# Split operands for output jobs 4 to 7 of the first layer's retention mixer

## The diff under test

Output jobs 4 to 7 use `t_form`. Their eight chunks are split as other weights are, and the four heads of `y` are split too: ScalarE writes the rounded part (`head_hi`), VectorE the rest (`head_lo`). The residual of jobs 4 to 7 adds two halves of a bank. The three weight slots borrowed for the value stage stay in use up to the first of these chunks. The order of loads is written out: D and S are direct and split output chunks, F and U the up projection's direct chunks (0 to 3) and its next six. `split_by` says up to which chunk the weights are split ahead of each residual: four of the six U chunks now, all six before.

```diff
...
 def direct(chunk):
-    return chunk[0] in ("w_o", "ple_w0", "gate0", "ple_w1", "swa_kv", "swa_o", "gate1") or (chunk[0] == "up0" and chunk[1] < FIRST)
+    if chunk[0] == "w_o":
+        return chunk[1] < 2 * FIRST_O
+    return chunk[0] in ("ple_w0", "gate0", "ple_w1", "swa_kv", "swa_o", "gate1") or (chunk[0] == "up0" and chunk[1] < FIRST)
+
+
+EARLY = 6
+OUT_ORDER = "DDDSDSS" "SDD" "DDSSSSUUUFFFFUUU"
 def chunk_plan():
...
         if pair == 0:
             plan += [("w_v", m) for m in range(2 * DV_T)]
     plan += [("w_v", 2 * DV_T + m) for m in range(2 * DV_T)]
-    outs = [("w_o", 2 * m + c) for c in range(2) for m in range(FIRST_O)] + [("w_o", c) for c in range(2 * FIRST_O, 2 * KT)]
-    early = W_SLOTS + 3
-    for i, chunk in enumerate(outs):
-        plan.append(chunk)
-        n = i - (2 * KT - 1 - 2 * (early - 1))
-        if n >= 0 and n % 2 == 0:
-            plan.append(("up0", FIRST + n // 2))
-    plan += [("up0", m) for m in range(FIRST)]
+    outs = iter([("w_o", 2 * m + c) for c in range(2) for m in range(FIRST_O)])
+    split_outs = iter([("w_o", c) for c in range(2 * FIRST_O, 2 * KT)])
+    ups, first_ups = iter([("up0", m) for m in range(FIRST, FIRST + EARLY)]), iter([("up0", m) for m in range(FIRST)])
+    kinds = {"D": outs, "S": split_outs, "U": ups, "F": first_ups}
+    plan += [next(kinds[kind]) for kind in OUT_ORDER]
     plan += [("ple_w0", c) for c in range(2)]
-    plan += [("up0", m) for m in range(FIRST + early, FF_T)]
+    plan += [("up0", m) for m in range(FIRST + EARLY, FF_T)]
     plan += [("down0", c) for c in range(4 * KT)]
     plan += [("gate0", m) for m in range(KT)]
     plan += [("swa_kv", c) for c in range(2)]
...
         return NTH["w_v", job[1] * DV_T + i]
     if name == "down0":
         return NTH["down0", 4 * i + 3]
+    if name == "o":
+        return NTH["w_o", 2 * i + 1]
     if name in ("swa_q", "up1"):
         return NTH[name, 4 * i + 3]
     return NTH[name, i]
...
 V_FIRST, V_LAST, UP_FIRST = NTH["w_v", 0], NTH["w_v", RET_HEADS * DV_T - 1], NTH["up0", FIRST]
+OUT_FIRST, OUT_LAST = NTH["w_o", 2 * FIRST_O], NTH["w_o", 2 * KT - 1]
 W_SINCE = {n: slot for slot, n in enumerate(
-    [V_FIRST - KT + 2, V_FIRST - KT + 3, V_FIRST + 2] + [UP_FIRST + W_SLOTS + i for i in range(3)], W_SLOTS)}
+    [V_FIRST - KT + 2, V_FIRST - KT + 3, V_FIRST + 2, OUT_LAST - 1, OUT_LAST, UP_FIRST], W_SLOTS)}
 assert len(W_SINCE) == W_MORE
 W_SPIN, W_TURNS, W_MASKS = list(W_SINCE)[3:]
 W_GATES = [V_FIRST - KT - 1, V_FIRST - KT - 1, V_FIRST - 1, None, None, None]
 W_BORROWED = range(W_SLOTS, W_SLOTS + 3)
-W_PLACE = slot_plan(len(WEIGHTS), W_SLOTS, dict.fromkeys(W_SINCE, 1), dict.fromkeys(W_BORROWED, V_LAST - W_SLOTS - 2),
+W_PLACE = slot_plan(len(WEIGHTS), W_SLOTS, dict.fromkeys(W_SINCE, 1), dict.fromkeys(W_BORROWED, OUT_FIRST),
                     dict(zip(W_SINCE, W_GATES)))
-assert max(n for n, (s, _) in enumerate(W_PLACE) if s in W_BORROWED) <= V_LAST
+assert max(n for n, (s, _) in enumerate(W_PLACE) if s in W_BORROWED) <= OUT_LAST
 OUT_SINCE = CHUNKS.index(("w_o", 0))
 LATE_SINCE = OUT_SINCE + RAW_SLOTS + RAW_OUT
 X_LAST = CHUNKS.index(("x_feat", KT - 1))
...
 RAW_PLACE = slot_plan(len(CHUNKS), RAW_SLOTS,
                       {0: RAW_FIRST, OUT_SINCE: RAW_OUT, LATE_SINCE: RAW_LATE, PARTS_SINCE: RAW_WIDE + len(RAW_PARTS), RAW_SINCE: RAW_MORE},
                       dict.fromkeys(FIRST_SLOTS, X_LAST - RAW_SLOTS - RAW_FIRST + 1)
-                      | dict.fromkeys(OUT_SLOTS, CHUNKS.index(("w_o", 2 * KT - 1)) - RAW_SLOTS - RAW_OUT)
+                      | dict.fromkeys(OUT_SLOTS, CHUNKS.index(("w_o", 2 * KT - 3)))
                       | dict.fromkeys(LATE_SLOTS, CHUNKS.index(("up0", 3 * FIRST)))
                       | dict.fromkeys(PARTS_SLOTS, PARTS_UNTIL) | dict.fromkeys(WIDE_SLOTS, 0))
 assert max(n for n, (s, _) in enumerate(RAW_PLACE) if s in FIRST_SLOTS) <= X_LAST
-assert max(n for n, (s, _) in enumerate(RAW_PLACE) if s in OUT_SLOTS) <= CHUNKS.index(("up0", FIRST - 1))
+assert all(CHUNKS[n][0] == "w_o" or direct(CHUNKS[n]) for n, (s, _) in enumerate(RAW_PLACE) if s in OUT_SLOTS)
 assert max(n for n, (s, _) in enumerate(RAW_PLACE) if s in WIDE_SLOTS) <= IN_STREAM[NTH["swa_q", 3]]
 assert max(n for n, (s, _) in enumerate(RAW_PLACE) if s in LATE_SLOTS) < CHUNKS.index(("up0", FF_T - KT))
...
         kt_, vt = far("kt", 5 * D, [P, WIN]), far("vt", 5 * D + WIN, [P, WIN])
         vn = far("vn", 5 * D + 2 * WIN, [P, 2, P])
         relu0 = far("relu0", 5 * D, [P, 4, WIN])
+        y_split = [far("y_split0", RET_HEADS * DV_T * WIN, [P, 2 * DV_T, 2, WIN], F32R),
+                   wide("y_split1", RAW_OUT * CHW, [P, 2 * DV_T, 2, WIN], F32R)]
         wl_split = wide("wl_split", 15 * D, [P, CHW], F32R)
         wh += [wh_window, wh_split, wh_far, wh_spin, wh_turns, wh_masks]
...
         o_sq, o_sq_last, o_stat, head_moments, head_var, head_sd, head_ready = (
             sem(n) for n in ("o_sq", "o_sq_last", "o_stat", "head_moments", "head_var", "head_sd", "head_ready"))
         y_done, y_done_last = sem("y_done"), sem("y_done_last")
+        y_hi, y_lo = sem("y_hi"), sem("y_lo")
         xp_done, xp_sq = sem("xp_done"), sem("xp_sq")
         ln_sums, ln_var, ln_sd, ln_rstd, ln_z, x_hi, x_res, x_lo = (
             sem(n) for n in ("ln_sums", "ln_var", "ln_sd", "ln_rstd", "ln_z", "x_hi", "x_res", "x_lo"))
...
             return CHUNK if t == JT - 1 else 0
+        def head_split(h, part):
+
+            return y_split[h // 2][:, h % 2 * DV_T:(h % 2 + 1) * DV_T, part, :]
+
         def head_sums(h):
             return (sums, sums_last)[h % 2]
...
                 return src, xs[:, 0, CHUNKS[n][1], part], xs[:, 1, CHUNKS[n][1], part]
             s = W_PLACE[IN_STREAM.index(n)][0]
             return src, wh[s][:, part], wl[s][:, part]
+
+        def split_by(m):
+
+            return (OUT_FIRST + 4, OUT_FIRST + 4, OUT_FIRST + 4, OUT_LAST - 1, UP_FIRST, UP_FIRST + 1, UP_FIRST + 2, UP_FIRST + 3)[m]
         def free(job):
             return bank_free[PLACE[job][0]]
...
             d_form([("o", m) for m in range(FIRST_O)], 2, lambda k: y[:, k, :], ready=y_ready, order=o_order,
                    between={2 * KT: lambda: head_mean(RET_HEADS - 1)})
             for m in range(FIRST_O, KT):
-                d_form([("o", m)], 2, lambda k: y[:, k, :])
+                t_form([("o", m)], 2, lambda k: y_split[k // (2 * DV_T)][:, k % (2 * DV_T), :, :],
+                       ready=(lambda k: pe.wait_ge(y_lo, k // DV_T + 1)) if m == FIRST_O else None)
             part = [None]
...
                 mixes(1, t)
                 if t % 2 == 0 and t < 3:
                     head_moments_of(t // 2)
+            def head_hi(h):
+
+                if h == RET_HEADS - 1:
+                    act.wait_ge(y_done_last, DV_T)
+                else:
+                    act.wait_ge(y_done, h + 1)
+                act.activation(head_split(h, 0), y[:, h * DV_T:(h + 1) * DV_T, :], ACT.Copy).then_inc(y_hi, 1)
+
             for h in range(2, 4):
                 for m in range(DV_T):
                     value(h, m)
+                    if h == 2 and m % 2 == 0:
+                        head_hi(m // 2)
                     if (h, m) == (3, 1):
                         head_moments_of(2)
+            head_hi(2)
+            split(OUT_FIRST + 1)
             head_moments_of(3)
             def root_of(n):
...
                 act.wait_ge(unscaled_out, m + 1)
                 act.activation(relu0[:, m, :], summed[:, m, :], ACT.Relu, scale=-1.0, bias=columns[:, m, 1:2]).then_inc(unscaled_relu, 1)
+            split(split_by(0) - 1)
+            head_hi(RET_HEADS - 1)
+            split(split_by(0))
             for m in range(1, KT):
                 squared(0, m - 1)
-                split(UP_FIRST + min(m, W_SLOTS + 3) - 1)
+                split(split_by(m))
             squared(0, KT - 1)
             root_of(0)
             normed_hi()
...
                     head_mean(1)
                 if t == 4:
                     head_normed(1)
+            def head_lo(h):
+
+                dv.wait_ge(y_hi, h + 1)
+                dv.tensor_tensor(head_split(h, 1), y[:, h * DV_T:(h + 1) * DV_T, :], head_split(h, 0).bitcast(F32),
+                                 ALU.subtract).then_inc(y_lo, 1)
+
             for h in range(2, 4):
                 for m in range(DV_T):
                     value(h, m)
+                    if h == 2 and m % 2 == 1:
+                        head_lo(m // 2)
                     if (h, m) == (3, 1):
                         head_mean(2)
                     if (h, m) == (3, 2):
                         head_normed(2)
+            head_lo(2)
+            split(OUT_FIRST + 1)
             head_mean(RET_HEADS - 1)
             dv.memset(average[:], 1.0 / D).then_inc(const_set, 1)
...
                 at_ = (RET_HEADS - 1) * DV_T + m
                 dv.tensor_tensor(y[:, at_, :], zlast[:, m, :], sg[:, at_, :], ALU.mult).then_inc(y_done_last, 1)
+            head_lo(RET_HEADS - 1)
```

(8 more changed lines are left out.)

## What the kernel has to compute

```python
def retention_mixer(x, w_in, gn_g, w_out):          # layer 0
    ...                                             # q, k, v, g = x @ w_in; rotary; 4 heads of 512
    o = (o_intra + o_cross...).reshape(B, S, RET_HEADS, RET_DV)
    y = jax.nn.silu(g) * head_layer_norm(o, gn_g)   # (1024, 2048)
    return y.astype(x.dtype) @ w_out                # (2048, 1024): the output jobs

# for each of the two layers
x = layer_norm(alpha * x + h, ln_mix_g[i], ln_mix_b[i])
x = layer_norm(alpha * x + sq_relu_mlp(x, mlp_w1[i], mlp_w2[i]), ln_ffn_g[i], ln_ffn_b[i])
x = x + jax.nn.sigmoid(x @ ple_w_gate[i]) * (p[i] @ ple_w_proj[i])
```

## Where the time went without the edit

| | before |
|---|---|
| time, median of 3 runs | 661.88 us (660.87 to 662.6) |
| profiled execution: time, span of the slowest core | 660.62 us, 658.8 us |
| TensorE busy | 651.3 us (99%) |
| VectorE busy | 443.9 us (67%) |
| ScalarE busy | 323.7 us (49%) |
| DMA | 143.19 MB, mean 217 GB/s |
| weight splits, ScalarE (L1217) and VectorE (L1574) | 111 each, mean 1055 ns and 1256 ns |

### Its profile

How to read it: one execution, slowest core, us unless ns; L and a number is a source line. 1 busy time by engine, 2 the same in 40 slices (tenths; PEclk the granted TensorE clock), 3 DMA queues, 4 the chain that set the end, 5 groups by cost and what they waited for, 6 DMA issues and landing times.

```text
span 658.8 us, 10059 instructions; the slowest of 8 cores (656.6 to 658.8 us)
## 1 busy us (share of the span) xinstructions
PE 651.3 (99%) x3796; PEld 590.5 (90%) x3796; DVE 443.9 (67%) x686; ACT 323.7 (49%) x523; POOL 59.5 (9%) x76
## 2 busy tenths in 40 slices
PE   8999999999999999999999999999999999999998
PEld 6888888999999999999999999999999657888864
DVE  3684452587627698655678888667377768989882
ACT  4432221276525545304367665555146567687742
POOL 0067462400001000000200000000000000000000
PEclk9999999999999999999999999999999999999999
DMA  8936336297722764578994566877397978899992
GB/s 241 320 125 165 118 100 114 61 253 232 224 95 92 197 220 160 193 223 256 296 307 164 190 211 231 259 225 228 101 308 260 323 257 240 295 326 340 316 341 89
DMA packets 40784, 143.19 MB, mean 217 GB/s; under 512 B 4832, under 2 KB 6032, under 8 KB 40736
## 3 DMA queue, kind: packets, MB, share of 16 engines
q1 hardware_dynamic: 38448, 135.55, 65.0%
q0 software_dynamic: 2288, 7.00, 4.5%
HBM read 141.22 MB, written 1.31 MB: 216 GB/s over the span
## 4 chain that ended last, share of the span: by engine, by line
PE 89%; DVE 4%; DMA 3%; issue 2%; ACT 1%; POOL 1%; DVEq 0%; SPq 0%; ACTq 0%
PE ps L737 23%; PE ps L741 10%; PE ps L712 8%; PE ps L754 5%; PE ps L758 5%; PE ps L757 5%; PE ps L898 3%; PE ps L902 3%; PE ps L901 3%; PE ps L767 3%; PE ps L851 3%; PE ps L856 3%; PE ps L855 3%; DMA raw<-in_up 2%; PE ps L882 2%
## 5 line engine op out<-in xcount | busy, mean ns | idle before, releaser
L1574 DVE TENSOR_TENSOR wl<-raw,wh 128x1024 fp32r<-128x1024 f32 x111 | 138.1, 1256 | 31.7 <-ACT wh L1217 31.0
L1217 ACT ACTIVATE wh<-raw 128x1024 fp32r<-128x1024 f32 x111 | 116.2, 1055 | 84.6 <-PE ps L737 61.6
L737 PE MATMUL ps<-xw,wh 128*128 128x384 f32 x376 | 108.5, 361 | 0.3 <-DVE wl L1574 0.3
L741 PE MATMUL ps<-xw,wl 128*128 128x192 f32 x376 | 94.3, 251 | 0.0
L741 PEld LDWEIGHTS ps<-xw,wl 128*128 128x128 f32 x376 | 71.8, 191 | 0.2
L737 PEld LDWEIGHTS ps<-xw,wh 128*128 128x128 f32 x376 | 70.6, 188 | 0.7 <-issue 0.5
L737 PE MATMUL ps<-h,wh 128*128 128x384 f32 x216 | 62.4, 361 | 0.0
L741 PE MATMUL ps<-h,wl 128*128 128x192 f32 x216 | 54.5, 252 | 0.0
L741 PEld LDWEIGHTS ps<-h,wl 128*128 128x128 f32 x216 | 41.3, 191 | 0.0
L737 PEld LDWEIGHTS ps<-h,wh 128*128 128x128 f32 x216 | 40.6, 188 | 0.0
L851 PE MATMUL ps<-xs,wh 128*128 128x512 f32 x80 | 31.7, 397 | 0.0
(11 more groups left out here) (338 smaller groups left out, 1563.1 us busy)
## 6 DMA issues: line engine op xcount, KB each, us to landing
raw<-in_down SPq DMA_DIRECT2D x44, 512.0 KB, 5.1
raw<-in_up SPq DMA_DIRECT2D x34, 512.0 KB, 7.9
raw<-in_w_g SPq DMA_DIRECT2D x16, 512.0 KB, 4.6
raw<-in_x_tok SPq DMA_DIRECT2D x16, 512.0 KB, 4.9
raw<-in_w_v SPq DMA_DIRECT2D x16, 512.0 KB, 4.2
raw_window<-in_down SPq DMA_DIRECT2D x11, 512.0 KB, 9.8
raw<-in_w_q SPq DMA_DIRECT2D x8, 512.0 KB, 6.0
raw<-in_gate SPq DMA_DIRECT2D x8, 512.0 KB, 9.3
```

The source lines that it names most:

```text
L737: first = pe.matmul(ps[:, b, 0:2 * WIN], wh[s][:, w], x, start=k == 0, stop=False)
L741: mm = pe.matmul(ps[:, b, WIN:2 * WIN], wl[s][:, w], x[:, 0], start=False, stop=k == chunks * KT - 1)
L1217: act.activation(wh[slot][:], raw[r][:], ACT.Copy).then_inc(raw_hi, 1)
L1574: dv.tensor_tensor(lo, src, hi.bitcast(F32), ALU.subtract).then_inc(raw_lo, 1)
```

## Expected

TensorE was taken to set the pace where the change acts. Split products save 2.6 us and the load wait 0.4 us, less 0.1 us taken off: 661.9 - 2.9 = 659.0 us, range 657.6 to 661.4.

## Timing with the edit

Run time went up by 0.59%.

| | before | after |
|---|---|---|
| time, median of 8 executions | 661.94 us | 665.87 us |
| ratio, 95% interval | | 1.0059 (1.0045 to 1.0073) |
| profiled execution: time, span of the slowest core | 660.62, 658.8 us | 667.51, 665.7 us |
| median span of the two dies' cores | 658.1, 656.9 us | 661.8, 662.4 us |
| TensorE busy | 651.3 us (99%) | 652.3 us (98%) |

The change costs 3.9 us (0.6%); 2.9 us less had been forecast. In some executions of every kernel here two or more cores run at a lower clock throughout; ratios are of executions without that. The profiled core after (core 7) is the slowest of eight.

What follows compares the result with a forecast made beforehand.

Steps and rivals of the forecast that it cites:

- Split products are 0.041 us shorter, 2.6 us in 64 of them: Output jobs 4 to 7: split form takes 0.285 us a product, plain 0.326; 64 products save 2.6 us.
- The 0.4 us wait for an up weight goes with the new load order: First layer's up projection: TensorE loses 0.4 us waiting for a weight; earlier loads should remove it.
- The added work, about 15 us, fits into VectorE's idle time, since 35 of 42 us would be busy; 0.1 us taken off: Value and output stages: about 15 us of splits, subtractions and additions; output stage has 35 of 42 us on VectorE.
- The up stage, short of two split weights, costs at most a little: Up stage: two moved splits, 2.4 us, meet VectorE 48.11 of 57 us busy; four splits in hand should cover it.
- The other side: splits that wait for their loads hold up the residual and the norm, 664 us: Output stage: splits waiting for loads delay residual and norm; 664 us if a third of 15 us shows; slower 0.07.

## Looking back

### Why the prediction failed

The change made the kernel 3.9 us slower (665.87 us for 661.94, ratio 1.0059) where 2.9 us faster had been forecast. The main cause: the sums that the norm's statistics need came late, since each output job's residual was one step in a chain of hand-overs between VectorE and ScalarE, and this chain, several microseconds behind TensorE from the start, no longer caught up. TensorE stood idle for 3.86 us, and its granted clock fell to 0.50 behind that and cost 1.7 to 3.3 us more, by core. With VectorE's half of each split moved one residual later (so that its last one comes behind the last residual), and nothing else, the changed kernel took 657.43 us (0.9961 of the kernel before); the same move in the kernel before changed nothing (1.0006).

The steps of the forecast:

- **Split products are 0.041 us shorter, 2.6 us in 64 of them.** Right in kind, and 0.2 us too large. Eight split products took 2.28 us as forecast, and the four jobs took 18.4 us for 20.8, 2.4 us less.
- **The 0.4 us wait for an up weight goes with the new load order.** It went: the eight products behind the last output job ran without a gap. But it was a wait of the profiled core. There the eight products took 2.99 us before; on the other seven cores of the same execution they took 2.63 us, so most cores had nothing to gain. What the load order gave was not tried apart from the rest.
- **The added work, about 15 us, fits into VectorE's idle time, since 35 of 42 us would be busy; 0.1 us taken off.** This is the step that failed. The volume was no larger than reckoned: VectorE was busy 18.10 of 21 us and 13.94 of 21.4 us, 32 of 42. But busy time says nothing of order. VectorE's program ran: wait 1.35 us for ScalarE's half of a split, split, then the residual; ScalarE's ran: wait for that residual's `xp`, square, scale, then the next half. That makes a loop that no idle time shortens, 3.83 us a job before and 4.22 us after, 0.39 us being the added addition. In both kernels the residual of the fifth output job started over 6 us behind the end of its products. With jobs of 5.2 us it caught up 1.4 us a job; with jobs of 4.58 us and the longer loop only 0.35 us, and the last residual started 5.1 us behind its products. The kernel before had no split ahead of its last residual, the changed one does: without it the wait shrank from 3.86 to 1.4 us and the kernel took 660.63 us (0.9998). And the faster products themselves made TensorE ask earlier, by 2.7 us on the profiled cores. The slack there had been small: the last sum was done at 321.6 us and asked for at 323.4, and on the other seven cores it was done 1.4 us ahead. The forecast moved the question 3.0 us forward, so the trace before already said that TensorE would come to wait.
- **The up stage, short of two split weights, costs at most a little.** Right. TensorE was busy in all of its 57 us, and VectorE 48.68 us.
- **The other side: splits that wait for their loads hold up the residual and the norm, 664 us.** The place was right, the mechanism not. No load was waited for there; the split waited for the other engine's half. The clock was not in this account at all. It is 2.6 us of the loss on the profiled core, 2.7 us on average over the eight; with 17 idle products in place of the wait, which bring the sums no earlier, the clock stayed at 1.00 and the kernel was only 0.9 us slower than before, ratio 1.0013.

On the clock, the rows show two levels: 1.00 before the wait, 0.50 in the 2.1 us behind it. The Trainium skill, "TensorE: Matmul & The Clock Gate", Part 1, says that the activity gate passes half the pulses (1.2 GHz) or all of them (2.4 GHz) and nothing between; by that rule, the 0.64 of the next stretch is a mix in time, and the trace agrees: three products take 1.94 us from 327.45 us, as much as six do at full speed, and from 330.01 us on three take 0.98 us.

The same page, under "HAM oscillation — how this bites in real kernels", prices such a spell as its length times the share of clock withheld. With the rows of this kernel (2.1 us at 0.50 and 4.4 us at 0.64) that estimate is 1.05 + 1.58 = 2.6 us, and the trace of this core agrees with 2.61 us.

What stays open: the three parts of the lateness (the added addition, the split ahead of the last residual, TensorE's earlier question) were not all tried one by one; only the split was. Why a short wait lowers the clock on some cores and not on others is open too. A first attempt to fill the wait, with 18 idle products, put them behind a bank that the same residual frees, so they ran after a wait of 3.3 us and the kernel was slower still (1.0099).

### What to carry to other kernels

When work is added to an engine with idle time, look for where it stands in the program: if two engines hand a result back and forth once per job, count the round's length in the timeline and compare it with the pace of the engine that bounds the kernel, at the new pace. A round that is shorter is not enough: here it was 4.22 us for jobs of 4.58 us. Read also how far behind the loop starts (6.2 us) and how much it makes up a job (0.35 us). Look at more than the slowest core before a small wait is counted as a gain. For each place where the bounding engine asks for something, read the slack before (asked at, ready at): a faster producer of demand eats it first. If one engine finishes work begun by another, let it lag one round behind, so that it finds the first half ready.

### What the runs showed of the hardware

A wait of TensorE costs more than its length, and not the same on each core. A wait of 3.8 to 3.9 us lowered the clock on all eight cores (mean clock 0.994 to 0.997) and cost 1.7 to 3.3 us more. A 1.4 us wait lowered it on two of eight cores where it was traced (by the mean clocks, on two to five in each of ten executions) and not on the others, and those it hit spanned about 2 us more (658.4 us at 0.997 beside 655.9 us at 1.000); since the slowest core counts, the kernel paid for it every time. Where idle products ran behind a wait of 3.3 us, the clock stayed at 1.00 on core 2 and was at 0.64 and 0.65 on core 0 in the next 4.8 us. With idle products in place of the wait it stayed at 1.00.
